# Products with V for two heads at once in the attention over a prompt

**Profiler page.** One profiled execution on the slowest core, in us unless ns is written; L12 is line 12 of the kernel. 1 busy time (PEld: TensorE's weight loads), 2 busy tenths in 40 slices (PEclk: granted clock), 3 DMA queues, 4 the chain that ended last, 5 costly groups with the idle time before them and its releaser, 6 DMA issues.

```text
span 3904.2 us, 62811 instructions
## 1 busy us (share of the span) xinstructions
PE 3684.6 (94%) x23087; PEld 3101.8 (79%) x23087; DVE 1550.6 (40%) x3855; ACT 945.2 (24%) x2033; POOL 864.8 (22%) x1030
## 2 busy tenths in 40 slices
PE   7999999977899999985999999999999999999998
PEld 6888888864677777764888888888888888888887
DVE  4343433317667666531322244322343222532223
ACT  1000000004566666640210022100221001220012
POOL 1101010014543332231222232222222222222222
PEclk9999999987999999985999999999999999999999
DMA  7665554544654333245455555555564555545553
GB/s 236 181 193 163 182 172 153 162 129 132 169 170 128 108 93 98 72 127 180 139 152 151 152 167 176 152 152 152 163 188 145 152 151 172 165 138 152 151 153 104
DMA packets 367906, 592.82 MB, mean 152 GB/s; under 512 B 37668, under 2 KB 141364, under 8 KB 366429
## 3 DMA queue, kind: packets, MB, share of 16 engines
q1 hardware_dynamic: 356982, 571.61, 49.4%
q10 hardware_dynamic: 9151, 10.29, 1.0%
q0 software_dynamic: 1472, 6.90, 0.6%
HBM read 514.90 MB, written 78.50 MB: 152 GB/s over the span
## 4 chain that ended last, share of the span: by engine, by line
PE 51%; DVE 1%; ACT 1%; POOL 0%; issue 0%; DMA 0%; SPq 0%; DVEq 0%; POOLq 0%
PE ps_ty L1816 21%; PE ps_tz L1816 14%; PE ps_tx L1816 14%; PE ps_a L1749 1%; POOL h L1926 0%; DVE h_sums L1982 0%; PE ps_a L1765 0%; DMA w_ring<-in_w_proj 0%; ACT h_square L1871 0%; ACT h_gained L1859 0%; ACT p_projected L1881 0%; DVE u L2053 0%; DVE p L2068 0%; DVE h_sums L1983 0%; DVE h L2043 0%
## 5 line engine op out<-in xcount | busy, mean ns | idle before, releaser
L471 PE MATMUL ps_z<-x_gained,w_in_ring 128*128 128x257 f32 x2816 | 631.3, 384 | 29.4 <-DVE x_gained L512 23.1
L471 PEld LDWEIGHTS ps_z<-x_gained,w_in_ring 128*128 128x128 f32 x2816 | 537.2, 192 | 112.5 <-issue 33.4
L1816 PE MATMUL ps_tx<-ff,w_ring 128*128 128x257 f32 x1280 | 305.2, 381 | 7.8 <-DVE ff L1964 7.8
L1816 PE MATMUL ps_ty<-ff_sums,w_ring 128*128 128x257 f32 x1280 | 305.4, 381 | 0.0
L1816 PE MATMUL ps_ty<-h_sums,w_ring 128*128 128x257 f32 x1280 | 304.3, 380 | 0.2 <-issue 0.2
L1816 PE MATMUL ps_tx<-h_gained,w_ring 128*128 128x257 f32 x1280 | 303.3, 379 | 0.0
L1144 ACT ACTIVATE PT_pr<-ps_p 128x384 f32<-128x384 f32 (+4 forms) x576 | 257.1, 496 | 185.8 <-PE ps_p L1091 167.4
L1926 POOL TENSOR_TENSOR h<-h,u 128x257 f32<-128x257 f32 x192 | 135.2, 704 | 694.9 <-DVE u L2053 304.8
L1816 PEld LDWEIGHTS ps_tx<-ff,w_ring 128*128 128x128 f32 x1280 | 243.0, 190 | 44.0 <-issue 8.2
L1847 ACT ACTIVATE ff<-ff 128x257 f32<-128x257 f32 x256 | 107.0, 418 | 702.9 <-DVE ff L1997 702.9
L1816 PEld LDWEIGHTS ps_ty<-ff_sums,w_ring 128*128 128x128 f32 x1280 | 243.5, 190 | 36.3
(11 more groups left out here) (310 smaller groups left out, 5405.4 us busy)
## 6 DMA issues: line engine op xcount, KB each, us to landing
w_ring<-scratch_w_sums SPq DMA_DIRECT2D x640, 256.0 KB, 2.6
w_ring<-in_w_tail SPq DMA_DIRECT2D x480, 256.0 KB, 2.6
pages<-in_cache_cmp SPq DMA_DIRECT2D x512, 128.0 KB, 2.2
w_in_ring<-in_w_in SPq DMA_DIRECT2D x88, 512.0 KB, 4.5
w_blocks_pr<-in_w_tail SPq DMA_DIRECT2D x40, 1024.0 KB, 8.6
scratch_w_sums<-w_blocks_pr SPq DMA_DIRECT2D x40, 1024.0 KB, 5.3
x_gained<-in_xT SPq DMA_DIRECT2D x16, 514.0 KB, 7.3
ff<-scratch_mixT SPq DMA_DIRECT2D x8, 1028.0 KB, 6.7
```

The costliest lines, as they stand in the source:

```text
L471: mm = pe.matmul(o, wg[:, k] if name == "g" else wr[:, n % RING, k], aT[:, c % 2, k, h * HF:(h + 1) * HF], start=(k == 0), stop=(k == KT - 1))
L1816: mm = pe.matmul(bank[:, 0:HF], w[:, k], b, start=(name in ("P1", "P6", "P5") and k == 0), stop=(name in ("P2", "P4", "P3") and k == 3), s ...
```

**Timings so far.**

| what | value |
|---|---|
| time, median of 3 runs | 3900.79 us (3897.36 to 3902.58) |
| the profiled execution | 3905.96 us, span 3904.2 us |
| TensorE busy, whole span | 3684.6 us (94%) |
| 938 to 1725 us (attention): TensorE busy | 746.49 of 787.00 us, granted clock 0.98 |
| the same: VectorE, ScalarE, GpSimd busy | 504.05, 518.53, 268.20 us |
| ScalarE, copies of the transposed units (L1144) | 576 in 257.1 us, 496 ns each |
| ScalarE, exponentials (L1126) | 256 in 251.0 us, 982 ns each |

**Computes.**

```python
def win_attend(q, q_pos, k, v, k_pos, rel_bias):
    dist = q_pos[:, None] - k_pos[None, :]
    valid = (dist >= 0) & (dist < WINDOW) & (k_pos[None, :] >= 0)
    bias = jnp.transpose(rel_bias_lookup(rel_bias, dist), (2, 3, 0, 1))
    s = jnp.einsum('btgrd,bkgd->bgrtk', q, k, preferred_element_type=jnp.float32) * SCALE + bias
    p = jax.nn.softmax(jnp.where(valid, s, NEG), axis=-1)
    return jnp.einsum('bgrtk,bkgd->btgrd', p.astype(v.dtype), v)
...
    # selected branch: the same with the keys of the blocks that select_blocks(p_c, q_pos) names
    o_att = (gates[:, :, 0, ..., None] * o_c + gates[:, :, 1, ..., None] * o_s
             + gates[:, :, 2, ..., None] * o_w).reshape(B, T, ATT_WIDTH)
```

**Modification.** Turns of the two heads of a pair alternate by part: first head part 0, first head part 1, second head part 0, first head part 2, second head part 1, and so on. The copies of both heads lie side by side in `PT` (now 1024 columns wide), and one product with V takes 256 columns, the two heads, in the turn after the second head's transposes of that part. Scores are made for the whole next pair, spread over the turns of this pair, and a plan places the exponentials: that of group 0 in the turn after the item's last scores, that of group 1 in the turn after, if that is still ahead of the item's first transposes. `mix_bias` has one copy. To make room, some small buffers of the single tokens' part share memory with `S` and `o_att`.

```diff
+    for q in range(NT):
+        for kind in ("win", "sel"):
+            for pair in range(2):
+                if kind == "win" and pair and q + 1 < NT:
+                    complete[len(turns)] = [("cmp", q + 1)]
+                    turns.append(("unit", of_item[at["cmp", q + 1, 0]][0]))
+                    scored.append([])
+                i = at[kind, q, 2 * pair]
+                both = of_item[i], of_item[i + 1]
+                parts = len(both[0])
+                order = [(0, 0)] + [x for j in range(1, parts) for x in ((0, j), (1, j - 1))] + [(1, parts - 1)]
+                ahead = [u for x in soft[soft.index(i) + 2:soft.index(i) + 4] for u in of_item[x]]
+                for n, (second, j) in enumerate(order):
+                    if second:
+                        complete[len(turns)] = [(kind, q, pair, j)]
+                    turns.append(("unit", both[second][j]))
+                    scored.append(ahead[len(ahead) * n // len(order):len(ahead) * (n + 1) // len(order)])
+                    if (second, j, pair) == (0, parts - 1, 0):
+                        if kind == "sel" or q:
+                            turns.append(("coef_win", q) if kind == "sel" else ("coef_sel", q - 1))
+                            scored.append([])
...
+    for k in sorted(complete):
+        for x in complete[k]:
...
+            values[k + 1].append((x, 0, n, n))
...
+        k = max(scored_at.get(of_item[i][-1], 0), n == 1 and turn_of["unit", of_item[soft[0]][0]] - 1) + 1
+        while turns[k][0] != "unit":
+            k += 1
+        assert k < due
+        exps.setdefault(k, []).append((i, 0))
+        later = k + 1
+        while later < due and turns[later][0] != "unit":
+            later += 1
+        exps.setdefault(later if later < due else k, []).append((i, 1))
...
-                    for y in range(n):
+                    for y in range(y0, y1):
                         for g in range(2):
-                            mm = pe.matmul(o[half(g), 128 * r:128 * r + 128], v[:, k0 + y, half(g)],
-                                           PT[:, turn_no[u] % 3, g, 128 * y:128 * y + 128], start=(begin and y == 0),
+                            mm = pe.matmul(o[half(g), 256 * pair:256 * pair + 256], v[:, k0 + y, half(g)],
+                                           PT[:, side, g, 256 * y:256 * y + 256], start=(j == 0 and y == 0),
                                            stop=(final and y == n - 1))
...
-                    if behind is not None:
-                        values(behind)
-                    behind = x if what == "unit" else None
+                    for e in value_plan[k]:
+                        values(*e)
                     for u in scored[k]:
                         scores(u)
...
+                                dst = PT[:, side % 3, g].rearrange("p (y r n) -> p r y n", y=4, r=2)[:, r % 2, 0:n]
+                            act.activation(dst, tbank(k, g)[0:rows, 0:w], ACT.Copy).then_inc(s_cp, 1)
+                        for j, g in exp_plan.get(k, []):
+                            exp(j, g)
...
-                    if q >= 2:
-                        pool.wait_ge(s_ev, 2 * scoring[last_unit("sel", q - 2, 3)] + 2)
+                    if q:
+                        pool.wait_ge(s_ev, 2 * scoring[last_unit("sel", q - 1, 3)] + 2)
```

More of the change, by code:

```diff
@@ L644, in prompt_keys @@
         iota, own4, lead, mine = (pack[:, a:a + n] for a, n in ((0, 128), (128, ROWS), (128 + ROWS, 128), (256 + ROWS, NB)))
-        p, pb2 = sb("rows_cmp", [ROWS, 256]), sb("phys_block", [ROWS, NPAGE, 2])
-        imp, junk = sb("importance", [ROWS, 128]), sb("picked", [ROWS, 128])
+        free = t["S"][0:ROWS, 2, 1]
+        p, pb2 = free[:, 128:384], free[:, 384:512].rearrange("p (a b) -> p a b", b=2)
+        imp, junk = free[:, 512:640], free[:, 640:768]
         top, idx = sb("top", [ROWS, 8]), sb("top_index", [ROWS, 8], U32)
@@ L900, in prompt_plan @@
         units += [(i, cuts[p], cuts[p + 1] - cuts[p]) for p in range(parts)]
+    soft = [i for i, x in enumerate(items) if x[0] != "cmp"]
     at = {x: i for i, x in enumerate(items)}
[L903 to L924, removed]
@@ L925, in prompt_plan @@
-    first = of_item[0] + of_item[soft[0]] + of_item[soft[1]]
-    return items, units, of_item, turns, scored, first
+    turns, scored, complete = [("unit", of_item[0][0])], [of_item[at["cmp", 1, 0]]], {0: [("cmp", 0)]}
+    for q in range(NT):
[19 more added lines that the diff above has]
+                            scored.append([])
+                if kind == "sel" and pair and q + 2 < NT:
+                    scored[-1] = scored[-1] + of_item[at["cmp", q + 2, 0]]
@@ new lines, in prompt_plan @@
+    turns.append(("coef_sel", NT - 1))
+    scored.append([])
+    first = of_item[0] + of_item[soft[0]] + of_item[soft[1]]
+    turn_of = {x: k for k, x in enumerate(turns)}
+    values = [[] for _ in range(len(turns) + 2)]
+    for k in sorted(complete):
+        for x in complete[k]:
+            if x[0] == "cmp":
+                values[k + 1].append((x, 0, 1, 1))
+                continue
+            n = units[turns[k][1]][2]
+            values[k + 1].append((x, 0, n, n))
+    exps = {}
@@ new lines, in prompt_plan @@
+    scored_at = {u: k for k, us in enumerate(scored) for u in us}
+    for n, i in enumerate(soft):
+        due = turn_of["unit", of_item[i][0]]
+        if n == 0:
+            exps.setdefault(0, []).extend([(i, 0), (i, 1)])
+            continue
+        k = max(scored_at.get(of_item[i][-1], 0), n == 1 and turn_of["unit", of_item[soft[0]][0]] - 1) + 1
[7 more added lines that the diff above has]
+        exps.setdefault(later if later < due else k, []).append((i, 1))
@@ new lines, in prompt_plan, with reused_after, columns @@
+    for n, i in enumerate(soft[3:]):
+        old = soft[n]
+        for u in of_item[i]:
+            if u in scored_at:
+                k = reused_after(units, of_item, turn_of, old, u)
+                assert k <= scored_at[u]
+    return items, units, of_item, turns, scored, first, values, exps
+def reused_after(units, of_item, turn_of, old, u):
+    def columns(x):
+        i, k0, n = units[x]
+        begin = k0 - units[of_item[i][0]][1]
+        return begin, begin + n
+    a, b = columns(u)
+    return max([turn_of["unit", x] for x in of_item[old] if columns(x)[0] < b and columns(x)[1] > a], default=-1)
@@ L929, in prompt @@
 def prompt(nc, d, t):
     SC = HD ** -0.5
-    items, units, of_item, turns, scored, first = prompt_plan()
+    items, units, of_item, turns, scored, first, value_plan, exp_plan = prompt_plan()
     side0, n_sides = [], 0
@@ L942, in prompt @@
     last_unit = lambda kind, q, r: of_item[item_at[kind, q, r]][-1]
-    turn_no = {x[1]: n for n, x in enumerate(x for x in turns if x[0] == "unit")}
+    held_of, held_no = {}, {}
+    for what, x in turns:
+        if what == "unit":
+            kind, q, r = items[units[x][0]]
+            key = (kind, q) if kind == "cmp" else (kind, q, r // 2, of_item[units[x][0]].index(x))
+            held_of[x] = held_no.setdefault(key, len(held_no))
+    value_no, first_value = {}, {}
+    for n, (key, y0, y1, _) in enumerate(e for es in value_plan for e in es):
+        value_no[key] = n + 1
+    by_no = {n: value_no[key] for key, n in held_no.items()}
+    last_value = lambda kind, q: value_no[(kind, q) if kind == "cmp" else (kind, q, 1, len(of_item[item_at[kind, q, 3]]) - 1)]
     other = [("cmp", 0)] + [x for q in range(NT) for x in [("cmp", q + 1)] * (q + 1 < NT) + [("sel", q)]]
@@ L1051, in scores, with values @@
                                 mm.then_inc(s_qk, 1)
-                def values(u):
-                    i, k0, n = units[u]
-                    kind, q, r = items[i]
+                def values(key, y0, y1, n):
+                    kind, q = key[0:2]
+                    pair, j = key[2:4] if kind != "cmp" else (0, 0)
+                    u = of_item[item_at[kind, q, 2 * pair + (kind != "cmp")]][j]
+                    k0, side = units[u][1], held_of[u] % 3
                     pe.wait_ge(s_cp, copies[turn_of["unit", u]] + 2)
                     o = O_win if kind == "win" else O_other
-                    if u == of_item[i][0] and r == 0:
+                    if (pair, j, y0) == (0, 0, 0):
                         if kind == "win":
@@ L1064, in values @@
                         for g in range(2):
-                            mm = pe.matmul(o[half(g), :], t["vcp"][:, half(g)], PT[0:64, turn_no[u] % 3, g], start=True, stop=True)
+                            mm = pe.matmul(o[half(g), :], t["vcp"][:, half(g)], PT[0:64, side, g, 0:512], start=True, stop=True)
                         mm.then_inc(s_pv, 1)
@@ L1068, in values @@
                     v = t["vw" if kind == "win" else "vs"]
-                    begin, final = u == of_item[i][0], u == of_item[i][-1]
-                    for y in range(n):
+                    final = j == len(of_item[item_at[kind, q, 2 * pair]]) - 1
+                    for y in range(y0, y1):
```

(51 more changed lines are left out.)

**Effect.** New time over old: 1.0067, so slower.

The changed kernel takes 3925.18 us (median of 4 runs, 3922.84 to 3927.76) against 3901.12 us: a ratio of 1.0067, interval 1.0054 to 1.0079, so it is slower by about 24 us. Its profiled execution took 3922.84 us.

What follows compares the result with a forecast made beforehand. TensorE was taken to bound the attention stage. The terms -22 - 12 + 12 + 5 summed to -17 us, giving 3884 us, range 3862 to 3912; chances 0.58 faster by over 0.2%, 0.21 within, 0.21 slower.

Steps and rivals of the forecast that it cites:

- TensorE as the limit: In the attention stage (938 to 1725 us), TensorE was taken as the limit, busy for 746 of 787 us.
- a record paid by its columns: Products with V: a record costs by its columns, so 256 columns at once bring little by themselves; estimated 55 ns a record.
- 136 fewer bursts of products, 22 us off the path: Products with V in attention: 136 fewer bursts, 0.16 us taken for each, about 22 us off the path.
- 12 us from waits for outputs and coefficients: TensorE's waits: most of 13.9 us for the compressed branch's output and a little of 9.9 us for coefficients go, 12 us.
- The second exponential, 12 us in the 16 pairs of the long blocks: Second head's second exponential comes behind copies, right ahead of its transposes: 0.3 to 1.3 us a pair, some 12 us lost.
- Short turns without products, 5 us in waits for the copies of the bank before: Short turns without V wait for copies of the bank before, costing about 5 us more.
- The single mixed bias: One copy of the mixed bias should cost nothing, as its readers are done before the next mask.

**Why the prediction was wrong.**

The forecast was 3884 us and faster; the kernel took 3925.18 us and is slower by 0.67%. The main cause: with the turns of two heads interleaved, the second head of a pair loses its lookahead. Its last scores are made in the turn before its pair begins, and from there maxima, two exponentials and the copies of the second turn follow one another; the transposes of the third turn wait for the end of that chain. TensorE's waits for exponentials rose from 8.7 to 31.2 us in the attention stage. Putting the exponentials of every second head late in the kernel before, with nothing else changed, raised them to 24.0 us and the time from 3902.21 to 3920.99 us. Starting the second head a turn later in the changed kernel, where items have three or four parts, took these waits from 20.9 to 0.8 us from 1200 us on and the time to 3904.71 us.

Two steps of the sum failed. The sum took 22 us off TensorE's busy time for fewer bursts of products, and that time rose by 0.7 us. It let TensorE's idle time rise by 5 us (12 and 5 more, 12 less), and it rose by 15.1. Together these are the 15.8 us by which the stage grew.

- **TensorE as the limit, and a record paid by its columns:** both held. The products of the changed kernel, 139.2 us for 1088 records in 80 bursts (products of one part in a row) and 75.1 us for 560 in 56, give about 111 ns for a record of 256 columns, as an estimate. For 128 columns the forecast worked out 55 ns a record and 0.22 us a burst, but counted 112 bursts of the window branch where the rows it used hold only 108, as block 0 lies ahead of them; with 108 it is 53 ns and 0.26 us. The Trainium skill (TensorE: Matmul & The Clock Gate, section "Wait — 56ns, not 53.3ns?") gives 55.6 ns between starts for 128 columns at the higher clock, with about 2.5 ns of it fixed; the trace comes near it with its 53 ns.
- **136 fewer bursts of products, 22 us off the path:** this step failed. The products fell by 29.6 us of busy time, more than forecast, but TensorE's busy time in the stage is 770.7 us after and 770.0 before. First, the transposes took 12.2 us more, and with them the busy times of all groups add up to only 12.3 us less. Second, groups overlap, and 13.0 us of overlap went too, so that none of this left TensorE's busy time. Over the kernels run here the busy time of the transposes goes roughly with the number of waits (for exponentials, copies and coefficient rows) that break them up: 245.6 us with 12 waits in the kernel before, 251.0 with 34 in that kernel with late exponentials, 257.8 with 67 in the changed kernel. From first to last that is about 0.22 us a wait beside its own length, as an estimate; it was not tried alone. And parts of the stage ran at the lower clock. The gain in the products comes from fewer bursts rather than wider ones: in the kernel before, with the products of two parts put side by side at 128 columns, they took 220.5 us against 243.9, and the time was 3893.77 us, a ratio of 0.9979 (0.9970 to 0.9989).
- **12 us from waits for outputs and coefficients:** near. The 13.9 us for the compressed branch's output went, and those for coefficients fell from 9.9 to 6.1 us. But 6.9 us of waits for the copy of the coefficient rows came up, which leaves 10.8 us.
- **The second exponential, 12 us in the 16 pairs of the long blocks:** right where it was looked for. In blocks 12 to 15 these waits rose from nothing to 12.5 us. That the totals agree is in part luck: eight pairs waited, 1.10 to 1.90 us each, where the forecast had 16 at 0.3 to 1.3 us. What failed is that the sum put them at nothing elsewhere: in blocks 1 to 11 they rose from 8.3 to 18.0 us. Moving both exponentials ahead of the copies gained only 5.7 us, which is not clear of the noise: the transposes then waited 23.1 us for copies.
- **Short turns without products, 5 us in waits for the copies of the bank before:** that wait hardly moved, from 3.3 to 4.1 us. With the products spread evenly over two turns the changed kernel did take 14.6 us less, 3910.59 us, and of the waits those for exponentials fell by 4.5 us (31.2 to 26.7) and those for copies of either kind by 5.5 (11.0 to 5.5), and the clock held 1.00 in blocks 12 to 15. Nor are turns without products a cost by themselves: the kernel before with its products put side by side has them too, and is faster. They cost where the next head's work is not ready.
- **The clock was left out of the sum.** Four stretches of blocks 12 to 15 of 6 to 7 us each, right behind waits of 1.58 to 1.90 us, show a mean granted clock of 0.72 to 0.76, between the levels of 1.2 and 2.4 GHz. Three times (1 - 0.72) x 6 and once (1 - 0.76) x 7 are 6.7 us lost, as an estimate; the kernel before shows 1.00 in these blocks. TensorE's busy time rose by 4.7 us there. The Trainium skill (TensorE: Matmul & The Clock Gate, section "What's actually happening") describes a clock that is throttled by default and released by activity; the drops behind waits agree with that.
- **The single mixed bias** shows no cost: VectorE's waits for it fell from 6.7 to 2.7 us.

The loss sits where the chain is longest. Blocks 1 to 11 gained 4.7 us; blocks 12 to 15, with exponentials over 1664 to 2048 columns, lost 19.5 us. What stays open: how the 19.5 us split between the late exponentials and the turns without products. The second head later gave back 5.0 of them, the products over two turns 10.7, and the late exponentials in the kernel before cost 9.5 there. And the two profiled executions differ by 16.9 us (3922.84 against 3905.96), of which the stage makes 15.8, while the medians differ by 24; the rest has no cause in the traces, and the beginning of the stage alone varied by 6.8 us between the profiled executions of all kernels here.

**What to carry to other kernels.**

When two items are worked side by side to merge their matmuls, count how far ahead of its first use each of them is prepared: the second one loses most of its lookahead, and a serial chain of maxima, exponentials and copies that was hidden comes to the fore. Price a merged matmul by its columns and its bursts, not by its instructions: here, putting the same 128-column products side by side gave most of the gain in the products with the heads left in their order. Count that gain on the engine's busy time as a whole, as a group's own busy time partly lies under its neighbours: 23.4 us less of products took 14.1 us off it. And when a wait is removed by a new order on one engine, look for it under another name before counting the gain, as it went from exponentials to copies here, and from exponentials to scores waiting for VectorE.

**What the runs showed of the hardware.**

A wait of TensorE of 1.6 to 1.9 us was followed by a stretch partly at the lower clock in four places of the long blocks, but not in all: behind waits of 1.49 us at 1701.81 and 1.90 us at 1728.14 the granted clock stayed 1.00. Behind the wait of 1.58 us at 1506.56, twelve product records that take 1.52 us at full clock took 2.78 us, so the wait cost at least 1.26 us beside its own length.
